# Layer norms of a transformer's last stage: mean and variance read from PSUM, the last norm's squares summed on TensorE, the output stored in more pieces

**Profiler page.** The page is one execution under the profiler, slowest core; times in us unless marked ns, Lnnn a source line. Parts: engine busy times, 40 slices in busy tenths (PEclk is TensorE's granted clock), DMA queues, the critical chain, the costliest instruction groups (busy, mean ns, idle before and its releaser), DMA issues.

```text
span 4749.4 us, 47091 instructions
## 1 busy us (share of the span) xinstructions
PE 4552.8 (96%) x19144; PEld 2441.6 (51%) x19144; DVE 2298.1 (48%) x3857; ACT 1274.8 (27%) x2001; POOL 45.4 (1%) x64
## 2 busy tenths in 40 slices
PE   8998999999998999999999989999999999999996
PEld 3554566655443666644447744555544444444442
DVE  5246556632056556423992222333543555556554
ACT  2003444423004445313013322333300311110023
POOL 1000000000000000000000000000000000000000
PEclk9999999999999999999999999999999999999997
DMA  6200000011110000100111000000011211111111
GB/s 251 93 31 22 1 1 1 1 75 67 36 40 13 1 1 1 71 20 21 36 40 32 27 27 27 15 18 18 19 44 59 70 40 45 45 45 62 45 53 62
DMA packets 46283, 187.02 MB, mean 39 GB/s; under 512 B 4673, under 2 KB 4673, under 8 KB 44289
## 3 DMA queue, kind: packets, MB, share of 16 engines
q1 hardware_dynamic: 35040, 131.09, 8.4%
q0 software_dynamic: 11040, 53.09, 3.0%
HBM read 174.72 MB, written 9.44 MB: 39 GB/s over the span
## 4 chain that ended last, share of the span: by engine, by line
PE 90%; DVE 5%; ACT 3%; issue 1%; DMA 0%; ACTq 0%; DVEq 0%; SPq 0%; POOL 0%; PEld 0%; PEldq 0%
PE psum L2155 20%; PE psum L407 14%; PE psum L1011 7%; PE psum L1189 5%; PE psum L1842 5%; PE psum L1433 5%; PE psum L1039 5%; PE psum L1025 4%; PE psum L2115 3%; PE psum L1546 2%; PE psum L1536 2%; PE psum L2127 2%; PE psum L1858 2%; PE psum L1573 2%; PE psum L1885 1%; PE psum L1868 1%
## 5 line engine op out<-in xcount | busy, mean ns | idle before, releaser
L2155 PE MATMUL psum<-arena 128*128 128x512 f32 x2184 | 939.0, 592 | 0.9 <-DVEq L391 0.9
L407 PE MATMUL psum<-arena 128*128 128x512 f32 (+1 forms) x1776 | 684.5, 548 | 0.0
L2155 PEld LDWEIGHTS psum<-arena 128*128 128x128 f32 x2184 | 413.0, 189 | 526.2 <-issue 524.9
L407 PEld LDWEIGHTS psum<-arena 128*128 128x128 f32 x1776 | 335.7, 189 | 348.0 <-issue 338.0
L1011 PE MATMUL psum<-arena 64*128 64x512 f32 (+3 forms) x1200 | 393.1, 540 | 15.3 <-ACT arena L966 14.1
L2467 DVE TENSOR_TENSOR arena<-arena,psum 128x512 f32<-128x512 f32 x280 | 192.5, 688 | 397.9 <-PE psum L2155 389.2
L1108 DVE TENSOR_REDUCE arena<-psum 128x1 f32<-128x1280 f32 (+1 forms) x216 | 290.7, 1367 | 115.3 <-PE psum L1011 115.3
L1025 PE MATMUL psum<-arena 128*128 128x128 f32 x1968 | 299.5, 279 | 25.5 <-ACT arena L1082 11.3
L1025 PEld LDWEIGHTS psum<-arena 128*128 128x128 f32 x1968 | 226.5, 141 | 177.1 <-issue 118.2
L1077 ACT ACTIVATE arena<-psum,arena 128x1280 f32<-128x1280 f32 (+1 forms) x216 | 265.0, 1231 | 126.6 <-DVE arena L1108 126.5
L1082 ACT ACTIVATE arena<-psum 128x512 f32<-128x512 f32 x294 | 170.6, 596 | 321.7 <-PE psum L1025 321.4
(11 more groups left out here) (283 smaller groups left out, 4659.8 us busy)
## 6 DMA issues: line engine op xcount, KB each, us to landing
arena<-stream SPq DMA_DIRECT2D x228, 512.0 KB, 3.5
arena<-mod_t POOLq DMA_DIRECT2D x32, 512.0 KB, 3.8
arena<-mod_w POOLq DMA_DIRECT2D x4, 2048.0 KB, 26.2
arena<-stream SPq DMA_DIRECT2D x6, 1024.0 KB, 9.8
arena<-x SPq DMA_DIRECT2D x4, 1280.0 KB, 16.2
arena<-x POOLq DMA_DIRECT2D x2, 2048.0 KB, 19.7
x_mid<-arena POOLq DMA_DIRECT2D x2, 2048.0 KB, 8.7
arena<-x_mid POOLq DMA_DIRECT2D x2, 2048.0 KB, 18.9
```

The source lines that it names most:

```text
L407: last = nc.tensor.matmul(ps(slot * SLOT + c0, n), lhsT=sb(w + k * P, P), rhs=rhs(k, c0, n), start=k == 0, stop=k == nk - 1)
L2155: last = nc.tensor.matmul(ps(pair_bank(j, p), HALF), lhsT=lhsT(k), rhs=rhs(k), start=k == 0, stop=k == nk - 1)
```

**Starting point.**

| | before |
|---|---|
| median of the timed runs | 4751.66 us |
| profiled execution, its time | 4751.12 us |
| profiled execution, its span | 4749.4 us |
| TensorE matmuls busy | 4552.8 us (96%) |
| VectorE busy | 2298.1 us (48%) |
| ScalarE busy | 1274.8 us (27%) |
| chain that ended last | PE 90%, DVE 5%, ACT 3%, issue 1% |
| granted TensorE clock, last of 40 slices | 7 tenths (9 or more in the others) |

**Computes.**

```python
def layer_norm_2(x, g, b):
    xf = x.astype(jnp.float32)
    mu = jnp.mean(xf, axis=-1, keepdims=True)
    var = jnp.mean(jnp.square(xf - mu), axis=-1, keepdims=True)
    return ((xf - mu) * lax.rsqrt(var + LN_EPS) * g.astype(jnp.float32) + b.astype(jnp.float32)).astype(x.dtype)

# second_block, from the mixing on
mixed = (jax.nn.sigmoid(gate_a) * y_a + jax.nn.sigmoid(gate_b) * y_b) @ w_out[i]
x = layer_norm_2(DEEPNORM_ALPHA * x + mixed, ln1_g[i], ln1_b[i])
h = causal_dwconv(x @ w_up[i], conv_w[i], conv_b[i])
h_gate, h_val = jnp.split(h, 2, axis=-1)
ffn = (jax.nn.silu(h_gate) * h_val) @ w_down[i]
x = layer_norm_2(DEEPNORM_ALPHA * x + ffn, ln2_g[i], ln2_b[i])
ple = jax.nn.sigmoid(x @ w_ple_gate[i]) * (p[i] @ w_ple[i])
x = layer_norm_2(DEEPNORM_ALPHA * x + ple, ln3_g[i], ln3_b[i])
```

**Patch.**

- Two constants are added: a matrix filled with 1/1024 (`avg`) and a column that holds the epsilon (`eps`). The arena grows by 136 columns, and what lies behind the constants moves by 129.
- With `avg` in place of ones, the products give mean and variance finished in PSUM. VectorE's steps for mean and variance are gone: the subtraction reads the mean from PSUM, and Ln reads the variance from PSUM with epsilon as its bias.
- In the last norm, (2, 1), VectorE no longer adds up the squares. TensorE takes each of the eight squared tiles in turn and accumulates them in PSUM.
- In the slots, the root moves from slot 5 to 4, and the scaled tiles go 3, 3 and 2 to slots 5, 6 and 7, where 4 and 4 went to slots 6 and 7.
- The last half is stored in pieces of 4, 2 and 2 tiles, each as its tiles are done.

```diff
--- before.py
+++ after.py
@@ -108,14 +108,14 @@
     return at, n
 
 
-CON, NCON = offsets(ident=P, ones=P, halves=P, turn_gqa=P, b_mod=LAYERS * 24, final_w=KD, vec=2 * KD, tri=P, later=P, bits=32)
+CON, NCON = offsets(ident=P, ones=P, halves=P, turn_gqa=P, b_mod=LAYERS * 24, final_w=KD, vec=2 * KD, tri=P, later=P, bits=32, avg=P, eps=1)
 TAB, NTAB = offsets(mla=T, gqa_cos=T, gqa_sin=T)
 PA, NPA = offsets(uqk=3 * 5 * P, uv=MH * MV, dw=2 * CK, dwb=2, lnw=2, lnb=2, pw=2 * CC, pwb=2, nw=KD, qn=2, kvn=1, gqn=1, gkn=1)
 PB, NPB = offsets(gate_up=512, b_gate=4, gla_n=8, ckv_n=1, uv=DH * DHD, ln1g=8, ln1b=8, cw=3 * 2 * KF, cb=2 * KF,
                   ln2g=8, ln2b=8, ln3g=8, ln3b=8)
 
 
-ARENA_COLS = 53000
+ARENA_COLS = 53136
 W_AT = 0
 CON_AT = W_AT + 2 * 1024
 PAR_AT = CON_AT + NCON
@@ -1267,6 +1267,7 @@
                     for k in NORM_SLOTS.get(m, ()):
                         affine(v - 1, k)
         t.next(ln_squares_used, 4)
+        t.next(ln_var, len(cols))
         t.eng.wait_ge(params_in.sem, t.next(params_in))
         root(out_last(l))
         for k in range(KD):
@@ -2008,9 +2009,10 @@
     PLAIN_BLOCKS = 2 * KD + 2 * 2 * PLAIN_FF
     P1, P2, P6, P7, P4, P5, P3 = range(1, 8)
     NORMED_IN = {("out2", 1): (0, 0), ("ple", 0): (1, 1), ("ple", 1): (2, 0)}
+    SQUARES_BY_DVE = KD * (len(chunks(TC)) + len(chunks(T)) + 5)
     SUB_SLOTS = {1: range(0, 4), 2: range(4, 8)}
     SQUARE_SLOTS = {2: range(1, 4), 3: range(4, 8)}
-    SCALE_SLOTS = {6: range(0, 4), 7: range(4, 8)}
+    SCALE_SLOTS = {5: range(0, 3), 6: range(3, 6), 7: range(6, 8)}
 
     def tail_loads():
 
@@ -2134,11 +2136,17 @@
 
         def mean(layer, v):
             t.eng.wait_ge(ln_summed.sem, t.next(ln_summed))
-            nc.tensor.matmul(ps(BANK6, HALF), lhsT=con("ones", P), rhs=ln_buffer(layer, 0, v), start=True, stop=True).then_inc(ln_mean.sem, 1)
+            nc.tensor.matmul(ps(BANK6, HALF), lhsT=con("avg", P), rhs=ln_buffer(layer, 0, v), start=True, stop=True).then_inc(ln_mean.sem, 1)
 
         def variance(layer, v):
             t.eng.wait_ge(ln_squares_summed.sem, t.next(ln_squares_summed))
-            nc.tensor.matmul(ps(BANK7, HALF), lhsT=con("ones", P), rhs=ln_buffer(layer, 2, v), start=True, stop=True).then_inc(ln_var.sem, 1)
+            nc.tensor.matmul(ps(BANK7, HALF), lhsT=con("avg", P), rhs=ln_buffer(layer, 2, v), start=True, stop=True).then_inc(ln_var.sem, 1)
+
+        def variance_of_squares(layer, v):
+            for k in range(KD):
+                t.eng.wait_ge(ln_squared.sem, SQUARES_BY_DVE + k + 1)
+                last = nc.tensor.matmul(ps(BANK7, HALF), lhsT=con("avg", P), rhs=ln_square(layer, k), start=k == 0, stop=k == KD - 1)
+                last.then_inc((ln_squares_used if k < KD - 1 else ln_var).sem, 1)
 
         def product(j, p, lhsT, rhs, nk):
             first = 7 * MIX_PAIRS if j >= MIX_PAIRS else 0
@@ -2244,7 +2252,7 @@
                 if i == 4:
                     variance(layer, w)
         mean(2, 1)
-        variance(2, 1)
+        variance_of_squares(2, 1)
 
     def act_tail(t):
 
@@ -2255,9 +2263,9 @@
             nc.scalar.activation(ln_square(layer, k), ln_tile(layer, k, v), ACT.Square).then_inc(ln_squared.sem, 1)
 
         def root(layer, v):
-            t.eng.wait_ge(ln_var_ready.sem, t.next(ln_var_ready))
+            t.eng.wait_ge(ln_var.sem, t.next(ln_var))
             r = ln_buffer(layer, 3, v)
-            nc.scalar.activation(r, r, ACT.Ln).then_inc(act_step.sem, 1)
+            nc.scalar.activation(r, ps(BANK7, HALF), ACT.Ln, bias=con("eps", 1)).then_inc(act_step.sem, 1)
             t.eng.wait_ge(act_step.sem, t.next(act_step))
             nc.scalar.activation(r, r, ACT.Exp, scale=-0.5).then_inc(ln_root.sem, 1)
 
@@ -2322,7 +2330,7 @@
             if i in SUB_SLOTS:
                 for k in SUB_SLOTS[i]:
                     square(0, 0, k)
-            if i == 5:
+            if i == 4:
                 root(0, 0)
             for k in SCALE_SLOTS.get(i, ()):
                 affine(0, 0, k)
@@ -2388,14 +2396,12 @@
                 else:
                     ins.then_inc(ln_summed.sem, 1)
 
-        def mean(layer, v):
-            t.eng.wait_ge(ln_mean.sem, t.next(ln_mean))
-            step(nc.vector.tensor_scalar(ln_buffer(layer, 1, v), ps(BANK6, HALF), 1.0 / D, None, ALU.mult))
-
         def centre(layer, v, tiles):
+            if 0 in tiles:
+                t.eng.wait_ge(ln_mean.sem, t.next(ln_mean))
             for k in tiles:
                 x = ln_tile(layer, k, v)
-                nc.vector.tensor_tensor(x, x, ln_buffer(layer, 1, v), ALU.subtract).then_inc(ln_centred.sem, 1)
+                nc.vector.tensor_tensor(x, x, ps(BANK6, HALF), ALU.subtract).then_inc(ln_centred.sem, 1)
 
         def squares(layer, v, tiles):
             for k in tiles:
@@ -2406,10 +2412,6 @@
                 if k == KD - 1:
                     t.eng.drain().then_inc(ln_squares_summed.sem, 1)
 
-        def variance(layer, v):
-            t.eng.wait_ge(ln_var.sem, t.next(ln_var))
-            nc.vector.tensor_scalar(ln_buffer(layer, 3, v), ps(BANK7, HALF), 1.0 / D, LN_EPS, ALU.mult, ALU.add).then_inc(ln_var_ready.sem, 1)
-
         def scale(layer, v, tiles):
             if 0 in tiles:
                 t.eng.wait_ge(ln_root.sem, t.next(ln_root))
@@ -2418,10 +2420,9 @@
                 nc.vector.tensor_tensor(x, x, ln_buffer(layer, 3, v), ALU.mult).then_inc(ln_scaled.sem, 1)
 
         def norm(layer, v):
-            mean(layer, v)
             centre(layer, v, range(KD))
-            squares(layer, v, range(1, KD))
-            variance(layer, v)
+            if (layer, v) != (2, 1):
+                squares(layer, v, range(1, KD))
             scale(layer, v, range(KD))
 
         def plain_up(v, i):
@@ -2596,12 +2597,8 @@
                 q += 1
                 summed(0, v, i)
                 if v:
-                    if i == 1:
-                        mean(0, 0)
                     centre(0, 0, SUB_SLOTS.get(i, ()))
                     squares(0, 0, SQUARE_SLOTS.get(i, ()))
-                    if i == 5:
-                        variance(0, 0)
                     scale(0, 0, SCALE_SLOTS.get(i, ()))
         norm(0, 1)
         for i in range(PLAIN_FF):
@@ -2628,12 +2625,8 @@
                 step(nc.vector.tensor_tensor(gate, gate, sb(PW_AT + (2 * i + v) * HALF, HALF), ALU.mult))
                 step(nc.vector.scalar_tensor_tensor(ln_tile(2, i, v), x_tile(i, v * HALF, HALF), ALPHA, gate, ALU.mult, ALU.add), ple_used)
                 summed(2, v, i)
-                if i == 1:
-                    mean(layer, w)
                 centre(layer, w, SUB_SLOTS.get(i, ()))
                 squares(layer, w, SQUARE_SLOTS.get(i, ()))
-                if i == 5:
-                    variance(layer, w)
                 scale(layer, w, SCALE_SLOTS.get(i, ()))
         norm(2, 1)
 
@@ -2726,11 +2719,13 @@
         t.eng.wait_ge(product_done.sem, 7 * (DOWN_START + KD // 2))
         eng.dma_start(sb(PT_IN_AT, 2 * T), io["p"]).then_inc(p_in.sem, 16)
         eng.dma_start(sb(WPLE_AT, 2 * T), io["ple"]).then_inc(p_in.sem, 16)
-        for v in range(2):
-            t.eng.wait_ge(ln_done.sem, t.next(ln_done, KD if v else 5 * KD))
-            halves = [a.rearrange("p (k c) -> p k c", c=T)[:, :, v * HALF:(v + 1) * HALF] for a in (io["out"], sb(Z_AT, KD * T))]
-            eng.dma_start(*halves).then_inc(stored.sem, 16)
-        t.eng.wait_ge(stored.sem, t.next(stored, 2))
+        t.eng.wait_ge(ln_done.sem, t.next(ln_done, 5 * KD))
+        for v, first, n in ((0, 0, KD), (1, 0, 4), (1, 4, 2), (1, 6, 2)):
+            if v:
+                t.eng.wait_ge(ln_done.sem, t.next(ln_done, n))
+            parts = [a.rearrange("p (k c) -> p k c", c=T)[:, first:first + n, v * HALF:(v + 1) * HALF] for a in (io["out"], sb(Z_AT, KD * T))]
+            eng.dma_start(*parts).then_inc(stored.sem, 16)
+        t.eng.wait_ge(stored.sem, t.next(stored, 4))
 
     @block.tensor
     def _(eng):
@@ -2826,6 +2821,8 @@
         out[p0:p0 + a.shape[0], CON[name]:CON[name] + a.shape[1]] = a
     put("ident", np.eye(P, dtype=np.float32))
     put("ones", np.ones((P, P), np.float32))
+    put("avg", np.full((P, P), 1.0 / D, np.float32))
+    put("eps", np.full((P, 1), LN_EPS, np.float32))
     put("halves", np.kron(np.eye(2, dtype=np.float32), np.ones((64, 64), np.float32)))
     put("turn_gqa", np.kron(np.eye(2, dtype=np.float32), turn_matrix(GD)))
     put("tri", np.triu(np.ones((P, P), np.float32)))
```

**Estimate beforehand.** TensorE was taken to bound the stage, with gaps waiting for a norm, and the last norm's chain and the store to set the end. Gains 2.8 + 1.3 + 1.5 + 1.2 + 0.9 + 1.3 + 3.2 = 12.2 gave 4739.5 us, range 4734.5 to 4745.

**After the run.** New time over old: 0.996, so close to no change.

| | before | after |
|---|---|---|
| median of the timed runs, measured together | 4749.74 us (4749.40 to 4751.81, 6 runs) | 4730.87 us (4729.84 to 4734.84, 6 runs) |
| ratio, 95% interval | | 0.996 [0.995, 0.997] |
| profiled execution, its span | 4749.4 us | 4731.9 us |
| TensorE busy | 4552.8 us | 4551.3 us |
| VectorE busy | 2298.1 us | 2283.5 us |

The kernel is 18.9 us faster, where 12.2 were forecast. 4730.87 us lies under the forecast range.

The account below looks back on a forecast made before the run.

Parts of the forecast that it names:

- The move of 129 columns: Nearly every operand shifts; 2 ns more on each of 19,144 matmul passes would add 38 us, giving 4778; slower 0.03.
- first ple half: Last stage: ScalarE reaches the last sigmoid 0.9 earlier and two affines fewer in slot 7 take 1.5; gain 2.8 us.
- out2 half: Half of the last stage with no sigmoids, its slots changed too: gain about 1.5 us.
- TensorE's wait for the squares: In the slots, TensorE's wait for the squares' sum loses about 0.45 us without the mean's step of 0.69.
- norm (1, 0): One of two norms, with (0, 1), put together at a gain of about 1.2 us.
- The second ple half: Last stage, where the sums feed the last norm: gain 1.3 us.
- the start of the last centring: Last norm: centring starts 0.9 us earlier, as the mean's step and two scales ahead of it go.
- The last norm from centring to Ln: TensorE starts 1.35 us after centring, sixteen passes take 9.94; 11.4 in place of 12.8, gain 1.3 us.
- a clock at the lower level throughout: Last norm's sixteen passes take 13.8 us, costing 3.9; together with slower PSUM subtractions 4745.2, one chance in six.
- The store: End of kernel: 2048 KB landed in 7.5 us, 512 KB in 3.5; with earlier pieces draining, gain 3.2 of 4.0.
- Subtractions from PSUM might run slower: 0.69 us instead of 0.61 each, costing up to 1.8 over three norms; with the lower clock, one chance in six.

**Why the forecast of 12 us faster had the side right and the size wrong.**

The change made the kernel 18.9 us faster, 4749.74 to 4730.87, where the forecast was 12.2. **The main cause is the set of edits to the last stage, 13.1 us: with the whole change in place but nothing in the arena moved, the kernel took 4738.11 us against 4751.20. What the forecast lacked was the second cause: the added constants move nearly all activations by 129 columns, and that alone, with the constants unused, took it from 4751.20 to 4743.76 us, 7.4 less.** With the edits in place the move is worth 5.8 us (18.9 less 13.1). (The two taken alone sum to 20.5, within 2 us of the whole; each median moves by a microsecond or two between sets of runs.)

- *The move of 129 columns was put in the forecast as a risk only, 2 ns more per matmul pass and 38 us slower, and the sum held nothing for it.* This is the step that failed, in sign and in size: the move gave 5.8 to 7.4 us. Before, activations start at column 7275, byte 29,100 of a partition, which is 12 past a multiple of 16. 129 columns, or one, bring them to a multiple of 16; 128 leave them 12 past one. (The parameters, 2,899 columns just ahead of them, go the other way, from a multiple of 16 to 4 past one.) One unused column took the kernel from 4750.12 to 4744.40 us, and 128 left it at 4750.12. The Trainium skill, page "SBUF — State Buffer", section "Specifications (TRN2)", has cache lines of 16 bytes and a penalty for each crossing to a new line. The runs agree with that in sign: a row of 512 fp32 values that starts on such a line touches 128 lines and not 129. That the crossing is the cause is argued, not shown, and the runs do not tell 16 bytes from 8.
- *What that does to TensorE.* At the full clock 144 passes take 62.07 us in place of 62.10, by estimate 2.2 us over the kernel. The rest is time at the lower clock of 1.2 GHz after gaps: in the unedited stages ahead of 3613 us it fell from 92.2 to 85.3 us with the change, and to 75.1 with the unused constants, and a lower clock costs half of such time where TensorE bounds. But with one column the profiled execution had 92.2 us, so this part is not in every execution, and that it makes up the rest of the gain is argued from the traces with less of it. The Trainium skill, page "TensorE: Matmul & The Clock Gate", section "What's actually happening", says the number of slow matmuls varies from run to run of one kernel. The traces, one of each kernel, fit that: in five of them the first eight passes of the up product follow the same 5.07 us of idle time and take 5.09, 5.40, 6.22, 6.27 and 6.70 us. Whether a better start makes the shorter cases more frequent, and why, was not settled.
- *Spreading the scaled tiles over three slots.* The forecast gave 2.8 us for the first ple half and 1.5 for the out2 half. Measured were 2.24 and 1.47. With the tiles and the root put back in their old slots the first ple half took 66.46 us again, as before the change, and the out2 half 116.92, where 116.98 was before.
- *TensorE's wait for the squares would lose 0.45 us in a slot.* It lost nothing: 0.30 us of idle time before, 0.26 after. The chain of waits before the change runs on TensorE while VectorE scales the mean, and enters VectorE only a slot later, at a sigmoid that waits for TensorE. 0.69 us off an engine was taken for 0.69 off the chain. For the same reason norm (1, 0) gained 0.02 us: the chain there runs on TensorE's product through the steps that went. That norm and (0, 1) together were put at 1.2 and gained 1.64. Of this 0.90 is the eight passes of the up product, 5.32 us in place of 6.22. The gap ahead of them was shorter, 3.66 in place of 5.07, but by the spread just given they took as little as 5.09 after the longer one, so part of the 0.90 may be luck. The other 0.72 is VectorE's step for the mean of norm (0, 1), which did lie on the chain.
- *The second ple half and the start of the last centring* were put at 1.3 and 0.9, together 2.2, and measured 2.18. The slots are 1.27 of it.
- *The last norm from centring to Ln* was put at 1.3 us less and is 2.32 less. Sixteen passes were taken as 9.94 us from a restart elsewhere and took 9.05 us, since the clock rose sooner, 3.9 us into them in place of 5.7. The rival, a clock at the lower level throughout, did not come. With VectorE's sum put back the stretch is 12.04 us in place of 10.50.
- *The store* was put at 3.2 us and gives 2.15: 9.79 us from the last issue to the end, against 11.94. The model of the last piece was a 512 KB load, landed in 3.5 us, with 0.8 added for earlier pieces that still drain. The two small pieces wait behind the first megabyte and took 5.4.
- *Subtractions from PSUM might run slower.* They did not: eight take 4.87 us, 4.91 from the arena.

The terms for the edited code sum to 12.2 in the forecast and 12.0 in the traces. That close a match is in part luck: the store (1.05) and the first ple half (0.56) gave less than forecast, the last norm from centring to Ln (1.02) and the two norms that run by themselves (0.44) gave more. The gap between 12.2 and 18.9 comes mainly from code that was not edited.

**What to carry to other kernels.**

When a diff changes the size of a buffer, list what lies behind it and compute its new start modulo 16 bytes: here one unused column was worth 5.7 us of 4750, and it is worth measuring as a variant of its own before an edit is credited. When a step leaves an engine, look in the chain of waits for it: off the chain it gives nothing. Where eight tiles gate the next stage, even out the tiles of the last slots, because each one there delays the restart.

**What the runs showed of the hardware that was not expected.**

- The start of fp32 operands moves TensorE's pace: 12 bytes past a multiple of 16, 144 passes of 512 columns take 62.10 us (kernel before, with 128 columns of gap, and with the change and nothing moved); on a multiple of 16 they take 62.07 (one column, 129 columns, the change, and the change with the old slots, with one store and with VectorE's sum). VectorE's busy time moved as well, 2298.1 us before, 2296.9 with one column and 2298.2 with 128.
- Eight subtractions of 512 columns take 4.87 us with the mean in PSUM and 4.91 us with it in the arena.
- Passes after a gap differ between kernels with the same work and the same gap: eight passes after 5.07 us of idle time took 5.09 us with one column and 6.70 with the unused constants, and the same sixteen passes after 5.08 us of idle time took 9.73 us with the change and 9.20 us with one store in its place.
